# Cached-value products of the decode attention: from VectorE (multiply and add, then a column sum) to TensorE between two units' tiles, with the head norms one unit later

## The chip, the cores and the metric

The kernel runs on one core of a Trainium2 chip. The metric is the device time of one execution in microseconds; the number before is the median of 3 runs.

## The reference, cut to what matters

One step of a one-layer hybrid decoder trunk for 512 prompt tokens and 8 sample (decode) tokens, all in float32, d_model 2048, 16 heads of 64, 256 cached positions. The part that the change touches is the attention of the 8 sample tokens over their cached keys and values:

```python
def dilated_attention_sample(q, k_new, v_new, cache_k, cache_v, rel_bias):
    ...
    for d in DILATIONS:
        ...
        s = jnp.einsum('bshd,bsjhd->bshj', q, kg, ...) * scale + bias
        ...
        e = jnp.exp(s - m[..., None])
        den = jnp.sum(e, axis=-1)
        o = jnp.einsum('bshj,bsjhd->bshd', e, vg.astype(jnp.float32)) / den[..., None]
    ...
    return merge_dilations(outs, maxes, dens)

def mix_inputs(x, g_mix, w_in, q_norm, k_norm):
    n = rms_norm(x, g_mix)
    proj = n @ w_in
    q, k, v, hc, bc, cc = jnp.split(proj, SPLITS, axis=-1)
    q = rms_norm(q.reshape(hs), q_norm)
    k = rms_norm(k.reshape(hs), k_norm)
    return q, k, v.reshape(hs), cc * hc, bc
```

Around it: a banded attention of the prompt tokens, a short convolution, an output projection, SwiGLU (d_ff 5632) and a gated per-layer input.

## The kernel before

Prompt and sample tokens stand side by side as 520 columns (T), features on the 128 partitions. A float32 product is made of three reduced-precision ones: each operand is split into a high part (ScalarE, `whi`) and a low part (VectorE, `wlo`), and TensorE does hi x hi, hi x lo, lo x hi. A *unit* is a block of weights of 8 tiles of 128 x 128; `unit()` runs 8 x 3 x 2 products of 260 columns over it. Weights land in two buffers and are split into four, so ScalarE's split number u + 4 waits for TensorE's end of unit u, and VectorE's for ScalarE's.

The input projection goes by head pairs: `pair(at, j, a)` runs 12 units (g = 0 to 11; v, k, q, h, C, B, two units each) for pair j, and behind each unit `attention(a, g)` does a piece of the attention of the pair before, a = j - 1, and `heads(j, a, g)` a piece of the norms, transposes and convolution of pair j. The first pair has no attention, the next seven turns are a loop, and the attention of the last pair runs behind the units of the output projection of the convolution part (`attention(KA - 1, i - 1)` behind unit i, i = 1 to 12). No scheduler reorders anything: each engine follows its own written list, in which VectorE and ScalarE begin every g with the split of unit g + 4, and semaphores tie the lists.

What concerns the change, in one turn:

- Sample attention. g = 1 to 3: cached keys `kv` times q on VectorE. g = 5 to 7: scores to rows, softmax, and back to columns: `p_cols` holds the probabilities, positions on the partitions, 16 columns (8 samples x 2 heads), for each of two blocks of 128 positions. The cached values then land in `kv` (one 128 x 128 tile for each sample and block). At g = 7 VectorE multiplies them by the probabilities (L1332, one for each block) and adds the two blocks (L1335). At g = 9 TensorE sums over positions with 8 products against a column of ones (L618) into PSUM bank `BANK_D`. VectorE starts `out_s` with the new token's part at g = 8 (L1337), adds the sums at g = 10 (L1344) and copies both heads' halves into `hid` (L1348); `s_out` counts these four steps.
- Head norms. ScalarE squares k (g = 7) and q (g = 8), TensorE sums over each head with `spread_sum(headsum, sq)` (L542; k at g = 8, q at g = 9), ScalarE takes the root (L905), VectorE inverts and scales in `norm_head` (L1456, L1458), ScalarE copies high parts (L951, L955, L930), VectorE makes the low parts (L1424, L1368). `s_qk2` tells TensorE that they are there; it waits for it ahead of the first scores (L586) of the next turn, at g = 0.
- `spread_sum` writes 2 x 260 columns: 260 at the start of bank `BANK_S` and 260 at the end of `BANK_D`, so that they stay clear of the sample results at the start of `BANK_D`:

```python
    aux_sum = (aux.rearrange("p b f -> p (b f)")[:, 0:2 * (1024 - HALF)]
               .rearrange("p (h t) -> p h t", h=2)[:, :, 0:HALF])
```

- g = 10: the convolution's taps (L1436 to L1441) and `v_lo` on VectorE, transposes of v on TensorE (L639, L641) with ScalarE's copies (L968 to L973). g = 11: transposes of k (L649 to L652), which wait for `s_out` of L1344. GpSimd squares finished tiles of `hid` (L1791, L1793) and issues the stores and the loads of the cache.

## Time and profile before

| | before |
|---|---|
| median of 3 runs | 2599.34 us (2598.85 to 2600.37) |
| the profiled execution, its own time | 2599.34 us |
| its span, first to last instruction | 2597.4 us |
| TensorE busy | 2521.3 us, 97% |
| VectorE busy | 1789.1 us, 69% |
| ScalarE busy | 929.5 us, 36% |
| GpSimd busy | 364.4 us, 14% |
| mean granted clock of TensorE | 0.989 |

The span is what the profiler saw; the time of the execution is 1.9 us longer. A busy engine is one whose instructions run, pipelined matmuls with modelled ends included. In a row of the timeline the first number is the start, the second the length of the instructions that were merged into it (their count is the last item), and brackets hold the idle time ahead of them with what ended it. The loop over pairs lies between some 60 and 750 us of the span, the attention of the last pair between 750 and 830.

### The profile page before, as it was taken

The numbers are of one execution on the slowest core, as the hardware profiler recorded it, in microseconds if no ns is written. First come the engines' busy times: TensorE is split into PE (matmuls) and PEld (weight loads), VectorE is DVE, ScalarE is ACT, GpSimd is POOL, SyncE is SP. The second block draws the span as 40 slices with busy tenths as digits, with TensorE's granted clock in tenths as the row PEclk, the third lists the DMA queues.
The fourth block names the chain that finished last, engine by engine and source line by source line (L and its number), as shares of the span: only waits on it lengthen the run. The fifth ranks groups of instructions, "written<-read, shape, count | busy, mean of one in ns | idle before, by whom it ended". The sixth has DMA issues, their size and how long they took to land. (4 is left out here: it accounts for less than half of the span.)

```text
span 2597.4 us, 52610 instructions
## 1 busy us (share of the span) xinstructions
PE 2521.3 (97%) x20676; PEld 2501.0 (96%) x20676; DVE 1789.1 (69%) x2182; ACT 929.5 (36%) x1256; POOL 364.4 (14%) x387
## 2 busy tenths in 40 slices
PE   6999999999989989999999999999999999999998
PEld 5989999999989989999999999999999999999998
DVE  6557777777786889988889888898533322455332
ACT  3333333333342334444444444444322211232221
POOL 5111101110121440000000000000000000142111
PEclk8999999999999989999999999999999999999999
DMA  5734333433344444445444454444655543233331
GB/s 148 213 104 122 105 105 105 128 102 110 101 124 131 118 122 115 131 114 153 130 122 130 121 153 130 113 130 130 223 191 175 158 140 115 80 93 97 106 109 57
DMA packets 482064, 328.30 MB, mean 126 GB/s; under 512 B 19399, under 2 KB 458219, under 8 KB 480969
## 3 DMA queue, kind: packets, MB, share of 16 engines
q1 hardware_dynamic: 449296, 248.38, 34.1%
q0 software_dynamic: 28960, 75.33, 9.0%
q10 hardware_dynamic: 3744, 3.74, 0.5%
q8 instruction: 40, 0.66, 0.1%
q14 instruction: 24, 0.19, 0.0%
HBM read 286.80 MB, written 44.91 MB: 128 GB/s over the span
## 5 line engine op out<-in xcount | busy, mean ns | idle before, releaser
L1254 DVE TENSOR_TENSOR wlo<-wraw,whi 128x1024 fp32r<-128x1024 f32 (+1 forms) x276 | 333.8, 1209 | 404.5 <-ACT whi L901 404.0
L901 ACT ACTIVATE whi<-wraw 128x1024 fp32r<-128x1024 f32 (+1 forms) x276 | 285.2, 1033 | 681.6 <-PE acc L536 593.4
L755 PE MATMUL acc<-xb_hi,whi 128*128 128x260 f32 x1232 | 349.5, 284 | 10.2 <-DVE xb_lo L1608 10.2
L756 PE MATMUL acc<-xb_lo,whi 128*128 128x260 f32 x1232 | 349.6, 284 | 0.0
L755 PE MATMUL acc<-xa_hi,whi 128*128 128x260 f32 x1232 | 349.0, 283 | 0.6 <-DVE wlo L1560 0.6
L757 PE MATMUL acc<-xb_hi,wlo 128*128 128x260 f32 x1232 | 349.2, 283 | 0.0
L756 PE MATMUL acc<-xa_lo,whi 128*128 128x260 f32 x1232 | 348.8, 283 | 0.0
L757 PE MATMUL acc<-xa_hi,wlo 128*128 128x260 f32 x1232 | 348.8, 283 | 0.0
L532 PE MATMUL acc<-slots_a,whi 128*128 128x260 f32 x1536 | 316.3, 288 | 3.7 <-DVE slots_a L1262 3.5
L536 PE MATMUL acc<-slots_a,wlo 128*128 128x260 f32 x1536 | 310.6, 284 | 0.0
L534 PE MATMUL acc<-slots_a,whi 128*128 128x260 f32 x1536 | 309.0, 282 | 0.0
L532 PE MATMUL acc<-slots_b,whi 128*128 128x260 f32 x1408 | 287.7, 286 | 4.6 <-DMA slots_b<-f_dram 2.9
L536 PE MATMUL acc<-slots_b,wlo 128*128 128x260 f32 x1408 | 285.2, 284 | 0.0
L534 PE MATMUL acc<-slots_b,whi 128*128 128x260 f32 x1408 | 283.5, 283 | 0.0
L1086 ACT ACTIVATE whi<-wraw 128x1024 fp32r<-128x1024 f32 x176 | 186.4, 1059 | 235.5 <-PE acc L757 122.7
L1560 DVE TENSOR_TENSOR wlo<-wraw,whi 128x1024 fp32r<-128x1024 f32 x176 | 215.5, 1225 | 71.0 <-ACT whi L1086 69.0
L532 PEld LDWEIGHTS acc<-slots_a,whi 128*128 128x128 f32 x1536 | 239.5, 190 | 5.7 <-DVE slots_a L1262 4.2
L755 PEld LDWEIGHTS acc<-xb_hi,whi 128*128 128x128 f32 x1232 | 233.3, 189 | 11.3 <-DVE xb_lo L1608 8.6
L534 PEld LDWEIGHTS acc<-slots_a,whi 128*128 128x128 f32 x1536 | 238.7, 190 | 0.0
L536 PEld LDWEIGHTS acc<-slots_a,wlo 128*128 128x128 f32 x1536 | 236.5, 189 | 0.0
L755 PEld LDWEIGHTS acc<-xa_hi,whi 128*128 128x128 f32 x1232 | 232.9, 189 | 0.9 <-DVE wlo L1560 0.8
L757 PEld LDWEIGHTS acc<-xb_hi,wlo 128*128 128x128 f32 x1232 | 233.0, 189 | 0.0
(300 smaller groups left out, 5192.4 us busy)
## 6 DMA issues: line engine op xcount, KB each, us to landing
wraw<-in_w_in SPq DMA_DIRECT2D x96, 512.0 KB, 4.0
blocks<-in_w_gate SPq DMA_DIRECT2D x88, 512.0 KB, 6.3
blocks<-in_w_up SPq DMA_DIRECT2D x88, 512.0 KB, 5.9
wraw<-in_w_down SPq DMA_DIRECT2D x48, 448.0 KB, 3.7
wraw<-in_w_out SPq DMA_DIRECT2D x32, 512.0 KB, 4.0
wraw<-in_w_ple_gate SPq DMA_DIRECT2D x32, 512.0 KB, 4.0
slots_b<-f_dram SPq DMA_DIRECT2D x28, 520.0 KB, 4.7
f_dram<-sig_t POOLq DMA_DIRECT2D x22, 520.0 KB, 3.2
```

The source lines that it names most:

```text
L532: mm(acc[:, slot, h, 0:HALF], w_h, x[:, 0, h * HALF:(h + 1) * HALF], start=begin, stop=False)
L534: mm(acc[:, slot, h, 0:HALF], w_h, x[:, 1, h * HALF:(h + 1) * HALF], start=False, stop=False)
L536: done = mm(acc[:, slot, h, 0:HALF], w_l, x[:, 0, h * HALF:(h + 1) * HALF], start=False, stop=end)
L755: mm(to, w_h, hi[:, n, X_OF[u], :], start=p == 0, stop=False)
L756: mm(to, w_h, lo[:, n, X_OF[u], :], start=False, stop=False)
L757: done = mm(to, w_l, hi[:, n, X_OF[u], :], start=False, stop=p == KP2 - 1)
L901: on(whi[:, u % HILO, 0:width], wraw[:, u % RAW, 0:width], ACT.Copy).then_inc(s_whi, 1)
L1086: on(whi[:, w % HILO, :], source, ACT.Copy).then_inc(s_whi, 1)
L1254: V.tensor_tensor(wlo[:, u % HILO, 0:width], wraw[:, u % RAW, 0:width], whi[:, u % HILO, 0:width].bitcast(F32), ALU.subtract).then_inc(s_w ...
L1560: V.tensor_tensor(wlo[:, w % HILO, :], source, whi[:, w % HILO, :].bitcast(F32), ALU.subtract).then_inc(s_wlo, 1)
```

## The change

`p_cols` and the cached values now meet on TensorE. `cached_values(a, n)` is called in front of tile n of unit 9 (unit 10 of the output projection for the last pair); for n = 0 to 3 it issues four plain float32 products, for two samples and both blocks of positions, with the 128 x 128 tile of values as weights and the sample's two probability columns as the moving side, accumulated over the blocks. 16 products replace the 8 with a column of ones, and VectorE's two multiplies and the add go. All steps of `out_s` move to g = 9, and its add reads 16 columns of `BANK_D` in place of 8. `spread_sum` now uses the first 260 columns of `BANK_D`. So the k head sum moves to g = 9 and waits for `s_out` at its last step, the q head sum moves to g = 10, the wait for `s_out` at g = 11 goes, and the norms on ScalarE and VectorE move with them: k to g = 9, q to the end of g = 10, behind `v_lo` on VectorE and behind the copy of `vhi` on ScalarE.

```diff
--- before.py
+++ after.py
@@ -329,8 +329,7 @@
     def acc_of(slot):
         return acc[:, slot, :, 0:HALF]
 
-    aux_sum = (aux.rearrange("p b f -> p (b f)")[:, 0:2 * (1024 - HALF)]
-               .rearrange("p (h t) -> p h t", h=2)[:, :, 0:HALF])
+    aux_sum = aux[:, BANK_S:BANK_D + 1, 0:HALF]
 
 
     landed = [sem(f"unit_landed{i}") for i in range(RAW)]
@@ -371,7 +370,6 @@
         sem("row_step"), sem("row_exponentials"), sem("prob_columns"), sem("cached_values_weighted"),
         sem("sample_step"))
 
-    s_wv = sem("cached_values_times_prob")
     s_nsum, s_nroot, s_ninv = sem("norm_summed"), sem("norm_root"), sem("norm_rstd")
     l_res = [sem(f"residual_landed{i}") for i in range(2)]
     s_h = sem("h_tile_summed")
@@ -539,7 +537,7 @@
         def spread_sum(lhs, tile):
 
             for h in range(2):
-                done = mm(aux_sum[:, h, :], lhs[:, :], tile[:, h * HALF:(h + 1) * HALF], start=True, stop=True)
+                done = mm(aux[:, BANK_S + h, 0:HALF], lhs[:, :], tile[:, h * HALF:(h + 1) * HALF], start=True, stop=True)
             return done
 
         def products(out, hi, lo, rhi, rlo, begin, end):
@@ -548,7 +546,7 @@
             return mm(out, lo, rhi, start=False, stop=end)
 
 
-        def attention(a, g, final=False):
+        def attention(a, g):
             if g in (3, 5, 7, 9):
                 pair_of = (g - 3) // 2
                 q0 = pair_of % 2 * 2
@@ -610,28 +608,31 @@
                     done = nc.tensor.transpose(aux[:, BANK_D, t * 2 * DEC:(t + 1) * 2 * DEC],
                                                row[:, t * P:(t + 1) * P], ident[0:2 * DEC, 0:2 * DEC])
                 done.then_inc(s_str, 1)
+        def cached_values(a, n):
+
+            if n == 0:
+                pe.wait_ge(s_pc, a + 1)
+                pe.wait_ge(l_vc, 16 * a + 16)
+            if n < DEC // 2:
+                for b in (2 * n, 2 * n + 1):
+                    for t in range(KCACHE):
+                        done = mm(aux[:, BANK_D, 2 * b:2 * b + 2], kv[:, KCACHE * b + t, :],
+                                  p_cols[:, t, 2 * b:2 * b + 2], start=t == 0, stop=t == KCACHE - 1)
+                if n == DEC // 2 - 1:
+                    done.then_inc(s_spv, 1)
+
+
+        def heads(j, a, g):
             if g == 9:
-                if not final:
-                    pe.wait_ge(s_root, 2 * a + 3)
-                pe.wait_ge(s_wv, 3 * a + 3)
-                for b in range(DEC):
-                    done = mm(aux[:, BANK_D, b:b + 1], kv[:, KCACHE * b, :], ones[:, 0:1], start=True, stop=True)
-                done.then_inc(s_spv, 1)
-
-        def heads(j, a, g):
-            if g == 8:
                 if a is not None:
                     pe.wait_ge(s_biased, 8 * a + 8)
-                    pe.wait_ge(s_pc, a + 1)
-                else:
-                    pe.wait_ge(s_nroot, N_X)
+                    pe.wait_ge(s_out, 4 * a + 4)
                 pe.wait_ge(s_sq, 2 * j + 1)
                 spread_sum(headsum, sq).then_inc(s_ssq, 1)
-            if g == 9:
+            if g == 10:
                 pe.wait_ge(s_root, 2 * j + 1)
                 pe.wait_ge(s_sq, 2 * j + 2)
                 spread_sum(headsum, sq).then_inc(s_ssq, 1)
-            if g == 10:
                 if a is not None:
                     pe.wait_ge(s_pt2, 8 * a + 8)
                     pe.wait_ge(s_o, 2 * a + 2)
@@ -641,8 +642,6 @@
                     done = nc.tensor.transpose(aux[:, BANK_T, b * P:(b + 1) * P], v_t[:, b * P:(b + 1) * P], ident[:, :])
                 done.then_inc(s_nat, 1)
             if g == 11:
-                if a is not None:
-                    pe.wait_ge(s_out, 4 * a + 2)
                 pe.wait_ge(s_natsb, 5 * j + 2)
                 pe.wait_ge(s_qk, 2 * j + 1)
                 pe.wait_ge(s_u, j + 1)
@@ -663,7 +662,8 @@
                     pe.wait_ge(s_cp0, 5)
                 unit(at, g, mixed, range(g % 2 * KU, (g % 2 + 1) * KU), n % 2, g % 2 == 0, g % 2 == 1,
                      (s_x, g * KU + 1) if a is None and g < 2 else None,
-                     transpose_later if a is None and g == 0 else None)
+                     transpose_later if a is None and g == 0 else
+                     (lambda n: cached_values(a, n)) if a is not None and g == 9 else None)
                 if a is None and g == 4:
                     pe.wait_ge(s_xt, KT)
                     pe.wait_ge(s_sqs, SQ_X)
@@ -720,7 +720,8 @@
         at = Span(U_CONV)
         for i in range(KT):
             pe.wait_ge(s_read, T_CONV + i - 1)
-            unit(at, i, mixed, range(KC), i % 2, True, True, (s_x, KT + 1) if i == 0 else None)
+            unit(at, i, mixed, range(KC), i % 2, True, True, (s_x, KT + 1) if i == 0 else None,
+                 (lambda n: cached_values(KA - 1, n)) if i == 10 else None)
             if i == 0:
                 pe.wait_ge(s_sqs, SQ_CONV)
                 pe.wait_ge(s_root, 2 * KA)
@@ -730,7 +731,7 @@
             if i == 1:
                 pe.wait_ge(s_nroot, N_CONV)
             if 1 <= i <= PAIR_UNITS:
-                attention(KA - 1, i - 1, final=True)
+                attention(KA - 1, i - 1)
             if i == 14:
                 pe.wait_ge(s_sqs, SQ_ATTN)
                 spread_sum(ones, acc_attn).then_inc(s_nsum, 1)
@@ -936,7 +937,7 @@
                     act.wait_ge(s_ssq, 2 * j)
                 act.wait_ge(s_read, 6 * j + 3)
                 on(sq[:, :], k_t[:, :], ACT.Square).then_inc(s_sq, 1)
-            if g == 8:
+            if g == 9:
                 act.wait_ge(s_ssq, 2 * j + 1)
                 if a is not None:
                     act.wait_ge(s_qk, 2 * j)
@@ -954,12 +955,9 @@
                     rows = slice((1 - e) * HD, (2 - e) * HD)
                     done = on(k_hi2[rows, e, :], k_t[e * HD:(e + 1) * HD, 0:SEQ], ACT.Copy)
                 done.then_inc(s_khi2, 1)
-            if g == 9:
+            if g == 10:
                 act.wait_ge(s_ssq, 2 * j + 2)
                 root_of(qk_rstd, HD).then_inc(s_root, 1)
-                if not last:
-                    q_hi(j, a is None)
-            if g == 10:
                 act.wait_ge(s_nat, 2 * j + 1)
                 if a is not None:
                     act.wait_ge(d_v, 16 * j)
@@ -971,6 +969,8 @@
                     act.wait_ge(s_pv, 4 * a + 4)
                 act.wait_ge(s_natsb, 5 * j + 1)
                 on(vhi[:, :, :], v_nat[:, :, :], ACT.Copy).then_inc(s_vhi, 1)
+                if not last:
+                    q_hi(j, a is None)
             if g == 11:
                 act.wait_ge(s_nat, 2 * j + 2)
                 if a is not None:
@@ -1262,7 +1262,7 @@
             return V.scalar_tensor_tensor(mixed(m)[:, 1, :], source, cols[:, gain:gain + 1],
                                           mixed(m)[:, 0, :].bitcast(F32), ALU.mult, ALU.subtract)
 
-        def attention(a, g, final=False):
+        def attention(a, g):
             if 1 <= g <= 8:
                 c = g - 1
                 w = (c % QB + 1) * P
@@ -1326,41 +1326,27 @@
             if g == 7:
                 dve.wait_ge(s_str, 2 * a + 2)
                 V.tensor_copy(p_cols.rearrange("p t c -> p (t c)"), aux[:, BANK_D, 0:3 * 2 * DEC]).then_inc(s_pc, 1)
+            if g == 9:
                 dve.wait_ge(s_pc, a + 1)
-                dve.wait_ge(l_vc, 16 * a + 16)
-                for t in range(KCACHE):
-                    V.tensor_tensor(cached(t), cached(t), p_cols[:, t, :].rearrange("p (b e) -> p b e", b=DEC)
-                                    .unsqueeze(3).broadcast_to([P, DEC, 2, HD]), ALU.mult).then_inc(s_wv, 1)
-                dve.wait_ge(s_wv, 3 * a + 2)
-                V.tensor_tensor(cached(0), cached(0), cached(1), ALU.add).then_inc(s_wv, 1)
-            if g == 8:
                 V.tensor_tensor(out_s[:, :, :], qkv_s[:, 2, :].unsqueeze(2).broadcast_to([P, DEC, 2]),
                                 p_cols[:, KCACHE, :].rearrange("p (b e) -> p b e", b=DEC), ALU.mult).then_inc(s_out, 1)
-            if g == 10:
                 dve.wait_ge(s_out, 4 * a + 1)
                 dve.wait_ge(s_spv, a + 1)
-                if not final:
-                    dve.wait_ge(s_root, 2 * a + 4)
                 V.tensor_tensor(out_s[:, :, :], out_s[:, :, :],
-                                aux[:, BANK_D, 0:DEC].unsqueeze(2).broadcast_to([P, DEC, 2]), ALU.add).then_inc(s_out, 1)
+                                aux[:, BANK_D, 0:2 * DEC].rearrange("p (b e) -> p b e", b=DEC), ALU.add).then_inc(s_out, 1)
                 dve.wait_ge(s_out, 4 * a + 2)
                 for e in range(2):
                     V.tensor_copy(hid[e * HD:(e + 1) * HD, a, SEQ:T], out_s[e * HD:(e + 1) * HD, :, e]).then_inc(s_out, 1)
-
-        def cached(t):
-            return kv.rearrange("p (b t) (e d) -> p t b e d", t=KCACHE, e=2)[:, t, :, :, :]
 
         def keys_times_q(e):
             part = kv.rearrange("p (b t) f -> p b t f", t=KCACHE)[:, 4 * e:4 * e + 4, :, :]
             return V.tensor_tensor(part, part, aux[:, BANK_D, :].rearrange("p (b f) -> p b f", b=4)
                                    .unsqueeze(2).broadcast_to([P, 4, KCACHE, P]), ALU.mult)
 
-        def norm_q(j, a):
+        def norm_q(j):
 
             norm_head(q_t, ROWS["q"], 2 * j + 1)
             V.tensor_copy(qkv_s[:, 0, :], q_t[:, SEQ:T]).then_inc(s_cols, 1)
-            if a is not None:
-                dve.wait_ge(s_out, 4 * a + 1)
             V.tensor_copy(qkv_s[:, 2, :], v_t[:, SEQ:T]).then_inc(s_cols, 1)
             dve.wait_ge(s_qkhi, 2 * j + 2)
             for e in range(2):
@@ -1412,9 +1398,6 @@
                 scaled(gate_t[:, :], 0, rstd).then_inc(s_read, 1)
                 dve.wait_ge(s_read, 6 * j + 5)
                 V.tensor_tensor(u_t[:, 2:2 + T], conv[:, :], gate_t[:, :], ALU.mult).then_inc(s_u, 1)
-                if not last:
-                    norm_q(j, a)
-            if g == 8:
                 norm_head(k_t, ROWS["k"], 2 * j)
                 V.tensor_copy(qkv_s[:, 1, :], k_t[:, SEQ:T]).then_inc(s_cols, 1)
                 dve.wait_ge(s_qkhi, 2 * j + 1)
@@ -1441,6 +1424,8 @@
                     V.scalar_tensor_tensor(conv[:, SEQ:T], old[:, :, t], tap(t), conv[:, SEQ:T],
                                            ALU.mult, ALU.add).then_inc(s_tap, 1)
                 v_lo(j)
+                if not last:
+                    norm_q(j)
             if g == 11:
                 dve.wait_ge(s_unit, 12 * j + 12)
                 scaled(gate_t[:, :], 1, rstd).then_inc(s_read, 1)
@@ -1502,7 +1487,7 @@
 
         at = Span(U_CONV)
         conv_lo(KC - 1)
-        norm_q(KA - 1, KA - 2)
+        norm_q(KA - 1)
         for i in range(KT):
             m = (KA + i) % KT
             split(at, i + HILO)
@@ -1519,7 +1504,7 @@
             dve.wait_ge(l_res[i % 2], 16 * (i // 2 + 1))
             V.tensor_tensor(hid[:, m, :], act_t[:, :], res[:, i % 2, :], ALU.add).then_inc(s_h, 1)
             if 1 <= i <= PAIR_UNITS:
-                attention(KA - 1, i - 1, final=True)
+                attention(KA - 1, i - 1)
             if i < KA - 1 or i == 11:
                 t = min(i, KA - 1)
                 dve.wait_ge(s_xhi, KT + KC + t + 1)
```

## Rows read from the trace of the kernel before

**Rows 1.** Busy time by stage in a steady turn; columns named in the first line.
```profile
core 0: us, PE busy (x) PEld busy (x) DVE busy (x) ACT busy (x) POOL busy (x), PEclk, DMA share, GB/s
250.00:345.00 95.00, 93.97 (x777) 92.40 (x776) 69.53 (x113) 34.91 (x62) 13.66 (x15) 1.00 0.41 116
```

**Rows 2.** What TensorE waited for, the waits that concern the loop over pairs.
```profile
PE aux L574 <- DVE prob L1293: 7.3, 2, 6.3
PE acc L532 <- DVE slots_c L1262: 7.1, 3, 3.0
PE aux L649 <- DVE hid L1348: 6.2, 6, 1.0
```

**Rows 3.** One turn in order of time, TensorE: start, us, what, count.
```profile
616.45 0.51 PE L532 MATMUL acc<-slots_c,whi 128*128 128x260 f32 x2
616.79 0.41 PE L534 MATMUL acc<-slots_c,whi 128*128 128x260 f32 x2
...
622.32 0.60 PE L574 MATMUL aux<-ident,prob 128*128 128x128 f32 x4
622.75 1.04 PE L542 MATMUL aux<-tmp,headsum 128*128 128x260 f32 x4
623.44 0.60 PE L532 MATMUL acc<-slots_a,whi 128*128 128x260 f32 x2
...
629.39 0.28 PE L546 MATMUL aux<-pthi,vhi 128*128 128x256 f32 x1
...
630.78 1.84 PE L618 MATMUL aux<-ones,kv 128*128 128x1 f32 x16
...
633.25 0.59 PE L532 MATMUL acc<-slots_c,whi 128*128 128x260 f32 x2
...
639.20 0.27 PE L639 MATMUL aux<-ident,v_t 128*8 128x128 f32 x1
...
646.70 0.27 PE L649 MATMUL aux<-ident,k_t 128*8 128x128 f32 x1 [1.04 <-DVE hid L1348]
...
653.18 0.22 PE L586 MATMUL aux<-k_hi,q_both 128*128 128x128 f32 x1
```

**Rows 4.** The same turn, ScalarE: the split behind unit 8.
```profile
622.51 1.06 ACT L901 ACTIVATE whi<-wraw 128x1024 fp32r<-128x1024 f32 x1 [2.38 <-PE acc L536]
```

**Rows 5.** The same turn, VectorE.
```profile
620.47 2.36 DVE L1332 TENSOR_TENSOR kv<-kv,p_cols 128x1024 f32<-128x1024 f32 x2
...
631.96 2.78 DVE L1424 TENSOR_TENSOR k_lo<-k_t,k_hi 64x512 fp32r<-64x512 f32 x4 [1.13 <-ACT k_hi L951]
634.77 1.23 DVE L1254 TENSOR_TENSOR wlo<-wraw,whi 128x1024 fp32r<-128x1024 f32 x1
636.03 0.69 DVE L1275 COPY hid<-aux 64x512 f32 x1
...
638.11 3.39 DVE L1456 RECIPROCAL tmp<-tmp 128x520 f32<-128x520 f32 x1
...
643.64 1.39 DVE L1368 TENSOR_TENSOR q_both<-q_t,q_both 64x512 fp32r<-64x512 f32 x2 [1.04 <-ACT q_both L931]
...
646.51 0.36 DVE L1348 COPY hid<-out_s 64x8 f32 x2
646.91 0.49 DVE L1436 TENSOR_SCALAR tmp<-u_t,cols 128x520 f32<-128x520 f32 x1
...
651.59 1.22 DVE L1254 TENSOR_TENSOR wlo<-wraw,whi 128x1024 fp32r<-128x1024 f32 x1
```

**Rows 6.** The first pair, VectorE: first tap and the split behind the taps.
```profile
123.13 0.64 DVE L1436 TENSOR_SCALAR tmp<-u_t,cols 128x520 f32<-128x520 f32 x1
...
126.14 1.22 DVE L1254 TENSOR_TENSOR wlo<-wraw,whi 128x1024 fp32r<-128x1024 f32 x1
```

**Rows 7.** The first pair, ScalarE: the copy of k.
```profile
135.73 0.60 ACT L980 ACTIVATE v_nat<-aux 128x512 f32<-128x512 f32 x1 [11.11 <-DMA out_v_prompt<-v_nat]
```

**Rows 8.** Stretches behind and around idle time of TensorE; PEclk is its granted clock.
```profile
141.00:145.00 4.00, 3.86 (x18) 3.86 (x19) 3.26 (x8) 0.88 (x3) 2.30 (x1) 0.50 0.61 173
...
751.00:754.00 3.00, 0.55 (x6) 0.41 (x4) 2.97 (x2) 2.34 (x2) 0.00 (x0) 1.00 0.61 174
```

## The prediction, on record ahead of the result

> **What bounds the kernel now.** I first read the page and the table by stage. In a steady turn of the loop over head pairs TensorE is busy for 93.97 us of 95 while VectorE has 69.53 [rows 1]: TensorE is the bound, and it never idles by more than a few per cent. So work taken off VectorE can only pay through the few idle places of TensorE, and the next view is therefore what TensorE waited for [rows 2]. Of its idle time, three groups lie in or just behind the loop: 6.2 us in 6 waits of the key transposes (L649) for VectorE's sample output, 7.3 us at L574 (6.3 us of it once, in the first turn of the loop), and 7.1 us at the first unit of the output projection. That is all the lighter VectorE could give back. The third view is one turn in order of time, on TensorE [rows 3], ScalarE [rows 4] and VectorE [rows 5]. The reader should look there at what starts after what, since the change moves work by one or two units. I call a unit's start and end by TensorE's starts, and E the moment when unit 9 ends (629.39, the first L546 behind it).
>
> **The change part by part.** (1) VectorE loses two products and an add over the 1024-element cached values, in each of 8 pairs: 2.36 us for the two [rows 5] and about 1.2 for the add, 3.6 us a pair. TensorE waited for none of it: the next operand split of VectorE still came in time. Worth nothing by itself.
>
> (2) TensorE's 8 one-column products a pair become 16 two-column products, four each in front of the first four tiles of unit 9 (of unit 10 of the output projection for the last pair). The 8 are 16 records between 630.78 and 632.48, where the q head sum starts: 1.70 us by the starts, 0.106 us a record [rows 3]; that 632.48 is 633.25 less the 0.77 us which the head sum takes behind them. One or two columns make no difference where 128 columns of weights are loaded for each. So 32 records take 3.40 us. Each group also ends in a change from plain float32 to the wide products: such a pair starts 0.34 us before the next (616.45 to 616.79), an ordinary one 0.24 (unit 10, 48 products in 5.95 us): 0.10 each, 0.4 for four. Bounds: from 2.8 us, if some weight loads hide under the wide products, to 4.2 with 0.2 us a change (the L532 pair at 623.44 lasts 0.60 us). Net of the 1.70: +2.1 us a pair.
> The Trainium skill ("TensorE: Matmul & The Clock Gate", "Back-to-back issue gap") gives about 81 ns for a narrow matmul in a sustained stream. By that 32 passes would be 2.6 us, and the sum about 6 us less over 8 pairs; the row with 0.106 us decides.
>
> (3) The k head sum moves from behind unit 8 to behind unit 9, the q head sum from 9 to 10. Two head sums remain, so TensorE's own work is equal. Unit 9 now starts at 622.75, not 623.44, takes 5.8 + 3.8 us, and E becomes 632.3: 2.9 us later.
>
> (4) The k head sum now writes over the bank that held the sample results, so it waits for all four steps of the sample output. In VectorE's order they stand behind the split of unit 13's weights. The wait is thus a chain from E: ScalarE starts its split 0.19 us after a unit's end (622.32 to 622.51) and takes 1.06 [rows 3, 4], VectorE starts its own at E+1.3 and the head copy L1275 1.26 us later (634.77 to 636.03), E+2.5; it takes 0.7; then four small operations of 0.17 to 0.18 us (the last two are 0.36 [rows 5]) with one handover, about 0.9. So the signal is out at E+4.1 and TensorE goes on at E+4.3. It has had only the value products, 1.39 us (629.39 to 630.78). New idle time: 2.9 us in each of 7 turns. Behind the head sum on TensorE's queue stand unit 10 and everything after it. Bounds: 2.3 (if the small steps overlap) to 3.6.
>
> (5) The key transposes no longer wait for the sample output: -1.0 us in 6 turns [rows 2].
>
> (6) Two norms move on VectorE: k from unit 8's time to 9's, q from 9's to behind the convolution taps of 10. VectorE will idle in units 8 and 9, and then has everything in a row. From E: the k head sum, 1.04 us long, ends at E+5.3, the root on ScalarE at E+6.0 (0.6 us, estimated from its 1.06 for 1024 elements; gate and u are done by E+5.8, with 636.03 to 638.11 less the copy's 0.7). From the start of the reciprocal to the start of the low parts there are 5.53 us (638.11 to 643.64, with ScalarE's copies in it; the same for k): E+11.5. The four k parts, 2.8 (631.96 to 634.77): E+14.3. Split 14, 1.2: E+15.5. Taps and vlo: 4.68 us in this turn (646.91 to 651.59), but 3.0 in the first (123.13 to 126.14 [rows 6]). The difference is GpSimd's squares, which run beside them here; in the changed kernel these start at E+4.1, beside gate and u. I take 3.0: E+18.5. The q norm, 5.53: E+24.1. Two q parts, 1.39: E+25.5, at TensorE E+25.7. TensorE needs them for the first scores, behind unit 12. It arrives at 1.39 + 2.9 + 0.69 (k head sum) + 5.95 (unit 10) + 0.69 (q head sum) + 6.46 (v transposes and unit 11: 639.20 to 646.70 less 1.04 idle) + 6.48 (transposes and unit 12) = E+24.6. So a second wait of about 1.1 us. Before, the way from E to the scores was 23.8 us (629.39 to 653.18). A turn therefore grows by 2.9 + (25.7 - 23.8) = 4.8 us. VectorE is then late for nothing else: split 15 is done at E+26.7, the split of 16 at about E+29.5, the first probabilities near E+31.5, just when unit 13 ends at E+31.7.
>
> (7) The ends. The first turn (no attention behind pair 0) has no wait of (4), but the chain of (6) is as long, and TensorE would wait some 4 to 6 us before the first scores. It already idles 6.3 us one unit later, since ScalarE waits 11.11 us for the store of v before it can copy k [rows 7]; that store is issued 0 to 1.4 us later. One idle time swallows the other: +1 us, between 0 and 6. The last turn has no q norm in it; VectorE's taps and the operand split that TensorE then waits for move by between 2.9 and 4.8 us: +4. The last pair's cached values, in the output projection: +2.1, with no wait at their end.
>
> Sum: 6 x 4.8 + 1 + 4 + 2.1 = 36 us. The profiled execution took 2599.34 us, a span of 2597.4 with 1.9 around it, and it is the median of the runs. 2599.3 + 36 = 2635 us, slower by 1.4%.
>
> **The rivals.** *The clock falls as well.* After 6.3 us of idle time, the clock was 0.50 (the 1.2 GHz level) from 141 to 145, four microseconds worth 2.0; after the 2.7 us idle inside 751 to 754 it stayed at 1.00 [rows 8]. My 2.9 us lies just above. For it: the narrow products ahead add little activity. Against: 1.1 us of the loss is given back at the second wait. 2 us less 1.1, plus a slower head sum of 0.5: +1.4 a turn, +10: 2645. The Trainium skill ("TensorE: Matmul & The Clock Gate", "HAM oscillation") says that an idle gap that comes back each turn can throttle the engine each turn; by rows 8 it would do so only for the longer gap.
> *VectorE's chain is longer.* GpSimd's squares lengthen gate and u, or the taps as now (1.7 us): 7 x 1.7 = 12 us more, 2647.
> *Only TensorE's part counts.* The second wait is absent, as the chain is 1 us shorter: 6 x 1.1 + 1 less, 2627; with the low bound of (2) too, 2620.
> *The other side: the narrow products hide.* If their weights load wholly under the wide products, 1.70 us x 8 = 13.6 are saved, with (5) 6.2 more. It only decides if the wait of (4) is under 2.8 us a turn; the chain there is three engines in a row, so with 2.9 it would end near no change. With the sample steps done in time it would be 2599 - 20 = 2580. Nothing in the trace shows records at no cost.
> *VectorE's relief pays for it.* It would have to remove the 7.3 and 7.1 us of rows 2. The first hangs on a store, the second on the same chain, now longer.
>
> **How the numbers follow.** Forecast as summed 0.50; clock 0.13; longer chain 0.15; only TensorE's part 0.13; hidden products or a relief 0.09, of which 0.05 ends faster. A measurement here tells about 0.2%, 5 us. Faster 0.05, same 0.04, slower 0.91. The range takes in both bounds of (2), the absent second wait and the two longer cases: 2616 to 2654.
>
> **What would show it.** L618's successor with 256 records and about 3.4 us a pair; unit 9 about 9.6 us long; a wait of the head sum (L542) for the sample output's copy, 7 times and near 2.9 us; L649's wait for it gone; a wait of the first scores (L586) for the q parts of about 1 us; turns 4.8 us longer; the clock in the loop at 1.00. It would be wrong if the sample steps get ahead of the split, if the records cost far less than 0.1 us between wide ones, or if the clock falls.

## The result, and the profile after

The changed kernel takes 2641.78 us (median of 4 runs, 2640.83 to 2642.21) against 2599.10 us before (4 runs, 2598.55 to 2600.37). The ratio is 1.0164, with a 95% interval of 1.0147 to 1.0179: slower by 1.6%, 42.7 us where 36 were forecast. The profiled execution's span is 2638.7 us, with a mean clock of 0.986 (before 2597.4 and 0.989).

First the waits of TensorE (releaser, then us in total, times, longest us), beside [rows 2]:

```profile
PE aux L540 <- DVE hid L1339: 19.9, 7, 2.9
...
PE acc L530 <- DVE slots_c L1262: 6.0, 2, 3.0
...
PE aux L584 <- issue: 4.3, 5, 2.3
...
PE aux L648 <- ACT small_nat L967: 3.0, 1, 3.0
...
PE aux L572 <- DVE prob L1293: 1.0, 1, 1.0
```

The forecast wait is there, 7 times and 2.9 us long. The old wait of the key transposes for the sample output is gone, and so are the 6.3 us which the first turn idled at L574 (now L572). The groups of TensorE that the change touches (busy us, mean ns of one, idle ahead):

```profile
L540 PE MATMUL aux<-tmp,headsum 128*128 128x260 f32 x64 | 21.7, 472 | 19.9 <-DVE hid L1339 19.9
L619 PE MATMUL aux<-p_cols,kv 128*128 128x2 f32 x256 | 30.4, 241 | 0.0
```

One turn on TensorE in order of time (start us, us, what), to be held against [rows 3]; its E is 658.49:

```profile
648.73 0.60 PE L572 MATMUL aux<-ident,prob 128*128 128x128 f32 x4
649.16 0.95 PE L619 MATMUL aux<-p_cols,kv 128*128 128x2 f32 x8
649.98 0.48 PE L530 MATMUL acc<-slots_a,whi 128*128 128x260 f32 x2
...
650.78 0.95 PE L619 MATMUL aux<-p_cols,kv 128*128 128x2 f32 x8
...
658.49 0.28 PE L544 MATMUL aux<-pthi,vhi 128*128 128x256 f32 x1
...
662.90 2.10 PE L540 MATMUL aux<-tmp,headsum 128*128 128x260 f32 x4 [2.86 <-DVE hid L1339]
...
671.17 1.04 PE L540 MATMUL aux<-tmp,headsum 128*128 128x260 f32 x4
672.05 0.27 PE L640 MATMUL aux<-ident,v_t 128*8 128x128 f32 x1
...
678.35 0.27 PE L648 MATMUL aux<-ident,k_t 128*8 128x128 f32 x1
...
685.26 0.30 PE L584 MATMUL aux<-k_hi,q_both 128*128 128x128 f32 x1 [0.33 <-issue]
```

Three things are to be seen. Unit 9 lasts from 649.16 to 658.49, 9.33 us (forecast 9.6). A narrow group starts 1.62 us before the next, of which 0.82 are its 8 records; eight ordinary tiles of 0.72 would be 5.76, so the four groups cost 3.57. The signal of the sample output comes at E+4.41 (forecast E+4.3). And the k head sum takes 2.10 us, where the q head sum takes 1.04: the same work on a slower clock. VectorE in the same turn, beside [rows 5]:

```profile
659.78 1.23 DVE L1254 TENSOR_TENSOR wlo<-wraw,whi 128x1024 fp32r<-128x1024 f32 x1 [7.93 <-ACT whi L902]
661.03 0.69 DVE L1275 COPY hid<-aux 64x512 f32 x1
...
662.29 0.36 DVE L1339 COPY hid<-out_s 64x8 f32 x2
...
663.42 1.11 DVE L1400 TENSOR_TENSOR u_t<-tmp 128x520 f32<-128x520 f32 x1
665.67 3.40 DVE L1441 RECIPROCAL tmp<-tmp 128x520 f32<-128x520 f32 x1 [1.14 <-ACT tmp L906]
...
671.21 2.78 DVE L1407 TENSOR_TENSOR k_lo<-k_t,k_hi 64x512 fp32r<-64x512 f32 x4 [1.13 <-ACT k_hi L952]
...
675.16 0.48 DVE L1419 TENSOR_SCALAR tmp<-u_t,cols 128x520 f32<-128x520 f32 x1
...
678.25 3.40 DVE L1441 RECIPROCAL tmp<-tmp 128x520 f32<-128x520 f32 x1
...
683.77 1.39 DVE L1354 TENSOR_TENSOR q_both<-q_t,q_both 64x512 fp32r<-64x512 f32 x2 [1.06 <-ACT q_both L932]
```

VectorE idles 7.93 us ahead of the split (the work taken off it has turned into idle time), and then runs the forecast row: split, head copy, samples, k norm, taps, q norm. The q parts end at E+26.7. In the turn that starts at 318.32 the clock stayed up and the head sum took its full-speed time:

```profile
387.65 1.14 PE L540 MATMUL aux<-tmp,headsum 128*128 128x260 f32 x4 [2.85 <-DVE hid L1339]
```

There the reciprocal starts at E+6.22 instead of E+7.18, and the scores at E+25.82 instead of E+26.77. The last view is the clock (length, busy us with counts of PE, PEld, DVE, ACT, POOL, then PEclk, DMA share, GB/s), beside [rows 8]:

```profile
386.00:391.00 5.00, 3.35 (x24) 3.24 (x25) 4.51 (x8) 1.13 (x2) 2.70 (x2) 1.00 0.87 258
477.00:482.00 5.00, 3.24 (x11) 2.86 (x12) 3.55 (x8) 1.10 (x2) 2.68 (x2) 0.66 0.78 236
662.00:666.00 4.00, 3.10 (x10) 2.73 (x11) 2.62 (x6) 0.97 (x2) 2.67 (x2) 0.59 0.74 226
791.00:795.00 4.00, 3.64 (x21) 3.64 (x22) 3.93 (x6) 0.00 (x0) 0.54 (x1) 0.68 0.24 67
```

In each of the first three ends one of the 2.86 us waits. In the first the clock stayed at 1.00, in the other two it fell to the 1.2 GHz level for part of the stretch. It fell behind 6 of the 7 waits. It also fell behind a 2.94 us wait at 791.36 after the loop, where the kernel before idled 2.70 and kept 1.00 [rows 8], and behind a 2.95 us wait at 779.22. At that second place the kernel before lost its clock too, 12 us ahead of the wait of [rows 8], in a wait and a stretch that neither the rows nor the prediction mention:

```profile
742.12 0.60 PE L532 MATMUL acc<-slots_c,whi 128*128 128x260 f32 x2 [3.04 <-DVE slots_c L1262]
```

```profile
743.00:746.00 3.00, 3.00 (x12) 2.62 (x12) 2.96 (x2) 0.00 (x0) 1.32 (x3) 0.53 0.50 147
```

**Where the time went.** The first scores of a turn start at 128.72, 223.01, 309.06, ..., 653.18, 751.22 before, and at 134.07, 226.75, 318.32, ..., 685.26, 788.08 after. Of the 41.3 us between the spans, 5.35 arise ahead of the first of these and 1.61 come back in the first turn, where the old 6.3 us of idle time is swallowed. The five turns that follow add 28.34, the last turn 4.78, and what lies behind it 4.4. The turn that kept its clock lasts 90.75 against 86.04 us (+4.7); the one before it 91.57, the three behind it 92.06 to 92.07. Of the 1.32 us between 90.75 and 92.07, 0.95 come from the slow head sum as above (E+26.77 against E+25.82); the other 0.36 lie between the scores and E.

### The profile page after: what moved, and what is told of

It reads as the page before. It is cut to its first block and busy times, and to the rows that moved or that the text cites. A ratio compares the mean times of both kernels' runs of the same rounds, so it can differ in the third digit from the quotient of the medians.

```text
span 2638.7 us, 52815 instructions
## 1 busy us (share of the span) xinstructions
PE 2546.8 (97%) x20804; PEld 2522.9 (96%) x20804; DVE 1754.2 (66%) x2158; ACT 929.6 (35%) x1256; POOL 362.7 (14%) x387
## 5 line engine op out<-in xcount | busy, mean ns | idle before, releaser
L532 PE MATMUL acc<-slots_a,whi 128*128 128x260 f32 x1536 | 309.3, 283 | 0.0
L532 PE MATMUL acc<-slots_b,whi 128*128 128x260 f32 x1408 | 282.8, 282 | 0.0
L532 PEld LDWEIGHTS acc<-slots_a,whi 128*128 128x128 f32 x1536 | 239.3, 190 | 0.0
```

Of the source, the lines that this page charges most:

```text
L532: mm(acc[:, slot, h, 0:HALF], w_h, x[:, 1, h * HALF:(h + 1) * HALF], start=False, stop=False)
```

## The experiments

Each run shared its chip with runs of the kernel before; ratios are to those, with 95% intervals. A turn is measured from first scores to first scores.

**The products alone.** The kernel before with TensorE's two-column products, in front of tiles 4 to 7 of unit 9; norms, head sums and banks stay.

```diff
-            if g == 9:
...
-                for b in range(DEC):
-                    done = mm(aux[:, BANK_D, b:b + 1], kv[:, KCACHE * b, :], ones[:, 0:1], start=True, stop=True)
+        def cached_values(a, n, final=False):
+            n = n - 4
...
+                for b in (2 * n, 2 * n + 1):
+                    for t in range(KCACHE):
+                        done = mm(aux[:, BANK_D, 2 * b:2 * b + 2], kv[:, KCACHE * b + t, :],
+                                  p_cols[:, t, 2 * b:2 * b + 2], start=t == 0, stop=t == KCACHE - 1)
```

> The kernel before with only the cached-value products moved to TensorE (four groups ahead of tiles 4 to 7 of unit 9); head sums, norms and their PSUM columns stay where they were. Theory (TensorE's own price is 2.1 us a pair, and the rest of the loss comes from the moved norms): the added 2.1 us meet the 1.0 us wait of the key transposes, which ends by VectorE's clock and not TensorE's, so 1.1 us in 6 turns and 2.1 in the two others: about 2610 us. Rival 1 (the products hide under the wide ones): 2599 or less. Rival 2 (TensorE's price is nearly the whole loss): above 2630.

2605.14 us, ratio 1.0027 (1.0015 to 1.0038). A turn takes 86.55 us, +0.51. The four groups' 3.57 less the 1.70 of the old products are +1.87; L649's wait no longer shows, and the turn is 1.36 shorter than that sum. So the products cost less than the 2.1 forecast, and on their own a tenth of what the whole change costs a turn. Over the whole run they cost 6.5 us, where 2610 in all, 11 us, was expected.

**The norms alone.** The changed kernel with the cached values back on VectorE and the eight one-column products behind unit 9.

```diff
-        def cached_values(a, n):
...
+            if g == 9:
+                pe.wait_ge(s_wv, 3 * a + 3)
+                for b in range(DEC):
+                    done = mm(aux[:, BANK_D, b:b + 1], kv[:, KCACHE * b, :], ones[:, 0:1], start=True, stop=True)
```

> The changed kernel with the cached-value products back on VectorE and the 8 products with a column of ones back behind unit 9; head sums, norms and the wait for the sample output stay moved. Theory: unit 9 ends 0.9 us earlier than before the change (one head sum less ahead of it), the head sum waits about 1.3 us, the clock stays up, and the chain from the end of unit 9 to the first scores is 25.7 us against 23.8: 1.0 us a turn, about 2605 us. Rival (the moved norms alone cost what is lost beyond 17 us, 25 us): 2624.

2611.09 us, ratio 1.0046 (1.0029 to 1.0063), 12.4 us more than the kernel before. The turn that kept its clock takes 87.24, +1.2; others 88.1 to 88.5. The expectation of 2605 had the clock staying up; it fell behind 6 of the 7 waits of the head sum, which last 1.12 to 1.18 us. One of them in the timeline of TensorE:

```profile
376.96 2.10 PE L541 MATMUL aux<-tmp,headsum 128*128 128x260 f32 x4 [1.18 <-DVE hid L1337]
```

The clock falls here behind 1.18 us of idle time, where 2.70 us did not bring it down in [rows 8]. What stood directly ahead was different: here the eight one-column products, there none. A wait of 1.46 us behind six transposes of 128 columns or fewer (it ends at 733.82 in the kernel before) kept 1.00 as well.

With the clock up, the two halves give +0.5 and +1.2 a turn, together +4.7; over the whole run 6.5 and 12.4 us alone, 42.7 together. An account by the rows of how they combine: with the norms moved, the way from E to the head sum leads through ScalarE and VectorE. The 1.70 us of products that the other half takes away behind E only lengthens the wait (2.86 - 1.17 = 1.69), and the 1.36 us that came back with the products alone (1.04 of it L649's wait) are already gone. What is left of the products is their full 3.57 us ahead of E: 1.19 + 3.57 = 4.76, against 4.71 measured.

**The k head sum without its wait.** Its second half goes to another bank, so it waits for nothing; the wait for the sample output moves to the q head sum.

```diff
+                    pe.wait_ge(s_pt2, 8 * a + 8)
+                pe.wait_ge(s_sq, 2 * j + 1)
+                for h in range(2):
+                    done = mm(aux[:, (BANK_S, BANK_T)[h], 0:HALF], headsum[:, :], sq[:, h * HALF:(h + 1) * HALF],
+                              start=True, stop=True)
+                done.then_inc(s_ssq, 1)
+            if g == 10:
+                if a is not None:
                     pe.wait_ge(s_out, 4 * a + 4)
-                pe.wait_ge(s_sq, 2 * j + 1)
-                spread_sum(headsum, sq).then_inc(s_ssq, 1)
-            if g == 10:
```

> The changed kernel with the second half of the k head sum in a bank that is free then, so that it does not wait for the sample output (ScalarE takes its root in two halves). Theory (VectorE's chain from the end of unit 9 to the first scores decides): the wait of 2.9 us at the head sum goes, but a wait of about 3.4 us before the first scores takes its place; only the 1.5 us by which VectorE starts its reciprocal earlier are gained a turn: about 2632 us. Rival (each wait of TensorE counts in full): 7 x 2.9 us less, 2621 us.

2641.76 us, ratio 1.0169 (1.0152 to 1.0186): nothing is gained, where 10 us were expected. TensorE's waits, and the first scores of the turn whose E is 663.07:

```profile
PE aux L584 <- issue: 26.4, 7, 3.8
```

```profile
688.63 0.30 PE L584 MATMUL aux<-k_hi,q_both 128*128 128x128 f32 x1 [3.78 <-issue]
```

3.78 is what the changed kernel waits at its two places in the turn that kept its clock, 2.85 and 0.92. The scores start at E+25.56, there at E+25.82, and each turn lasts 92.07 to 92.09 us. So the end of the turn hangs on VectorE's chain, and idle time in front of it only changes its place. The expected gain came from an earlier start of the reciprocal; it starts at E+5.96, only 0.26 sooner than in the changed kernel's turn with the clock up. And the fall of the clock now lies behind the scores, so that the way from the scores to the next E takes 66.53 us, against 64.93 to 65.29 there:

```profile
689.00:693.00 4.00, 4.00 (x24) 4.00 (x24) 3.72 (x6) 2.22 (x2) 3.55 (x6) 0.63 0.59 146
```

**The sample steps ahead of the split.** VectorE runs them before its split of unit 13's weights.

```diff
+                if a is not None and g == 9:
+                    sample_output(a)
                 split(at, g + HILO)
```

> The changed kernel with VectorE's four sample-output steps ahead of the split of unit 13's weights (they have their input some 3 us before unit 9 ends). Theory: the head sum no longer waits and VectorE's own chain is shorter by the steps' 0.9 us and the later root, 2.4 us a turn in all; a wait of 2 to 3 us before the first scores remains: about 2626 us. Rival (the wait at the head sum was the whole loss beyond TensorE's 17 us): 2616 us.

2632.36 us, ratio 1.0128 (1.0111 to 1.0144), 9 us under the changed kernel. The scores start at E+24.72, 1.1 us sooner, and a turn without a fall takes 90.0. A turn with one takes 91.24 to 92.35. The chain got shorter by what was taken out of it. The idle time left over, 2.94 us at the scores with ordinary tiles directly ahead, still cost the clock behind four of six waits in steady turns, which is where most of the excess over the expected 2626 lies.

**The idle time filled.** 23 products that nobody reads stand in front of the wait, so that TensorE stays busy; the chain from E to the scores takes 25.71 us, no longer than before. The changed kernel ran once more on the same chip.

```diff
+                    for n in range(23):
+                        mm(aux[:, BANK_S, 0:2 * P], vhi[:, n % QB, :], pthi[:, n % 3, 0:2, :], start=True, stop=True)
                     pe.wait_ge(s_out, 4 * a + 4)
```

> The changed kernel with 23 products that nobody reads (256 columns each, about 2.7 us together) in TensorE's idle time ahead of the k head sum. Theory (the idle time lets the clock fall, and the slow head sum starts VectorE's reciprocal late): the head sum's four records last 1.04 to 1.14 us in every turn and the turns take 91.1 us in place of 91.1 to 92.1: 3 to 4 us faster than the changed kernel, about 2638 us. Rival (the clock costs nothing, since the second wait takes it in): no difference, 2642 us.

> The changed kernel once more, on the chip of its neighbours: 2642 us by every theory. In its profile the first turn of the loop starts about 1.5 us earlier than in the kernel before, and the clock falls behind most of the waits at the k head sum.

2633.21 us (2630.61 to 2635.13), ratio 1.0127 (1.0112 to 1.0143), against 2640.3 (2634.65 to 2643.88), 1.0155 (1.0141 to 1.0169). More work on TensorE, 7 us less time. Every one of the seven k head sums now takes 1.14 us, as here behind the added products:

```profile
566.14 2.87 PE L630 MATMUL aux<-pthi,vhi 128*128 128x256 f32 x23
569.04 1.14 PE L540 MATMUL aux<-tmp,headsum 128*128 128x260 f32 x4
```

From the second scores to the seventh each turn lasts 91.00, 0.25 more than the changed kernel's turn with the clock up: 65.29 us from the scores to E, where that one has 64.93. Why I can't say. From the first scores to the last it is 650.37 us against 653.68 in the rerun's profile: 3.3 us for the clock in the loop. Another 2.8 lie behind it, and they are not all the clock's. There the changed kernel waits twice and its clock falls twice. The filled kernel loses its clock at the first of these waits alone, and for twice as long (the rerun has 0.66 over the five us from 778):

```profile
774.00:780.00 6.00, 5.65 (x22) 5.26 (x23) 4.87 (x6) 1.52 (x3) 2.56 (x3) 0.50 0.37 115
...
786.00:790.00 4.00, 3.52 (x29) 3.52 (x30) 3.93 (x6) 1.18 (x1) 0.54 (x1) 1.00 0.22 67
```

Its second wait is then 1.59 us instead of 2.94, and the clock stays at 1.00 behind it. A slow TensorE that comes late to a wait may be what shortens it; no run separates this.

**Without the wait of L649's group.** The kernel before, with the wait for the sample output taken out ahead of the key transposes. They don't write the bank of that output, and what next writes it stands behind a later step of VectorE.

```diff
             if g == 11:
-                if a is not None:
-                    pe.wait_ge(s_out, 4 * a + 2)
```

> The kernel before without the key transposes' wait for the sample output at g = 11 (what it guards is written again only at g = 1 of the next turn, behind another wait on VectorE that comes later in VectorE's list). Theory (these six waits of 1.0 us are all that VectorE's load costs TensorE in a turn): 6 us less, 2593 us. Rival (the wait moves to the next semaphore): 2599 us.

2595.61 us, ratio 0.9984 (0.9975 to 0.9993). A turn takes 85.17 (-0.87); 0.2 us of the wait come back one unit later.

**The products alone, without that wait.** The first experiment with the same edit.

> The products on TensorE with the norms in place (as in e1) and without the wait at g = 11. Theory: nothing waits any more, TensorE's work grows by 2.1 us in 8 pairs and 6 us of waits are gone: 2599 + 17 - 6 = 2610 us, the same as e1. Rival (the relieved VectorE lets TensorE gain more elsewhere): 2600 us or less.

2606.59 us, ratio 1.0028 (1.0016 to 1.0040), 86.55 a turn as in the first. In that kernel TensorE waits for nothing in a steady turn any more, and it is 11 us slower than the one above, 1.38 a turn: VectorE's relief pays for none of it. Of the 0.5 between 1.38 and 1.87, 0.2 is the wait that the longer unit covers; 0.3 I can't account for.

**The store of v sooner.** The kernel without the wait, and the store of the first v issued ahead of four of the seven bias stores.

```diff
-        for n in range(1, KA):
-            pool.wait_ge(s_unit, 7 + min(n, 4))
+        for n in range(1, 4):
+            pool.wait_ge(s_unit, 7 + n)
             store_skew(2 * n, 2 * n + 2)
...
+        store_rows(0, late_skews)
```

> The kernel before without the key transposes' wait (as e6), and with four of the seven bias stores of the first pair issued behind the store of v instead of ahead of it. Theory: the store of v lands some 6 us earlier, so ScalarE copies k earlier, the 6.3 us wait of TensorE in the first turn of the loop goes for the most part and the clock does not fall there: 5 to 7 us less than e6, about 2590 us. Rival (the store of v is late for the weight loads and not for the bias stores): 2595 us.

2593.30 us, ratio 0.9976 (0.9967 to 0.9985), ahead of both kernels. It is the lowest ratio of all, though its interval overlaps that of the kernel without the wait (0.9975 to 0.9993), so that what the order of the stores adds is not settled. 2590 was expected. ScalarE's waits of the first turn show why it isn't more, beside [rows 7]:

```profile
126.79 0.60 ACT L978 ACTIVATE v_nat<-aux 128x512 f32<-128x512 f32 x1 [2.26 <-DVE vlo L1372]
...
142.55 1.06 ACT L899 ACTIVATE whi<-wraw 128x1024 fp32r<-128x1024 f32 x1 [9.18 <-DMA wraw<-in_w_in]
```

The wait for the store is gone, and ScalarE now waits 9.18 us for a weight transfer a unit later; TensorE's 6.3 us at L574 became 5.2.

**Both, with the products.**

> e7 (products on TensorE, norms in place, no wait of the key transposes) with the same order of stores. Theory: TensorE's own 1.9 us in 8 pairs is what parts it from f1, so 11 to 15 us above it, about 2602 us. Rival (the relieved VectorE is worth something once the first turn's wait is gone): at or below f1.

2604.28 us, ratio 1.0023 (1.0013 to 1.0032), 11 us above the kernel it extends, as expected.

**The narrow groups twice.** The changed kernel, each group of eight products issued two times.

```diff
-                for b in (2 * n, 2 * n + 1):
+                for b in (2 * n, 2 * n + 1, 2 * n, 2 * n + 1):
```

> The changed kernel with each group of cached-value products issued twice (the second time gives the same values over again). Theory (all of it lies ahead of the end of unit 9, where VectorE's chain starts, and nothing behind it can give back): 3.4 us in 8 pairs, 27 us more than the changed kernel, about 2669 us. Rival (part of the 3.6 us is the four changes between kinds of products and not the products): 5 to 15 us more, 2647 to 2657 us.

2710.49 us, ratio 1.0426 (1.0410 to 1.0442), mean clock 0.964: 69 us above the changed kernel instead of 27. Neither theory had that. In the timeline of one unit 9 the third and fourth groups take nearly twice as long as the first two:

```profile
693.49 1.84 PE L619 MATMUL aux<-p_cols,kv 128*128 128x2 f32 x16
695.20 0.48 PE L530 MATMUL acc<-slots_a,whi 128*128 128x260 f32 x2
...
696.00 1.84 PE L619 MATMUL aux<-p_cols,kv 128*128 128x2 f32 x16
...
698.85 3.41 PE L619 MATMUL aux<-p_cols,kv 128*128 128x2 f32 x16
702.12 0.78 PE L530 MATMUL acc<-slots_a,whi 128*128 128x260 f32 x2
```

```profile
698.00:712.00 14.00, 14.00 (x69) 14.00 (x68) 0.00 (x0) 0.00 (x0) 1.93 (x2) 0.51 0.22 61
```

TensorE is busy for all 14 us of this stretch and has had no wait ahead of it, and yet its clock is 0.51. Two groups of 16 records came before it.

## Why the prediction came out as it did

The range and the sign held, and most of the steps; one rival that it kept apart was at work together with the forecast case.

- **(1) VectorE's relief is worth 0.** Right: 3.6 us of work became idle time ahead of the split, and in the runs with the products alone TensorE gained nothing from it. One row was misread on the way: the 7.1 us of L532 in [rows 2] are not one place but 2.64 us at 39, ahead of the loop, 1.46 at 734 and 3.04 at 742, the last alone at the first unit of the output projection.
- **(2) Narrow products, +2.1 us a pair.** Near: 0.82 us for 8 records (forecast 0.85), and 0.08 instead of 0.10 for the change behind them (0.80 for the tile, 0.72 without one). +1.87 a pair, 2 us less over eight. The figure of 81 ns that the prediction sets beside this is given in the Trainium skill ("TensorE: Matmul & The Clock Gate", "Back-to-back issue gap") for products of 128 columns; here 8 records of two columns took 0.82 us, 0.103 each.
- **(3), (4) E later by 2.9, a new wait of 2.9.** 2.7 (64.93 us from the scores at 318.32 to E, 62.24 before), and 2.80 to 2.86 seven times. Right in place, number and size.
- **(5) L649's wait gone.** Right. Taken alone it is worth 0.87 a turn.
- **(6) The chain, 25.7 us from E to the scores.** 25.8 where the clock stayed up, and the second wait 0.92 instead of 1.1. Within it one term was small by 0.4: the u product took 1.11 us instead of 0.70, beside GpSimd's squares. The taps took 3.09 (forecast 3.0, before 4.68). A turn with its clock costs 4.7 against 4.8. The bank experiment confirms the build: without the first wait, the second takes it all.
- **(7) The ends.** The first turn cost less: 5.35 - 1.61 = 3.7 up to the second scores, where 1 + 4.8 = 5.8 were in the sum; these 2.1 us hide a part of what the clock added. The last turn cost 4.8 for 4. Behind the loop it is 4.4 for 2.1, with a wait of 2.94 for 2.70 and the fallen clock behind it.
- **The rival "the clock falls as well"** was put apart at a chance of 0.13 and +10 us. This is the step that failed: the sum held a turn at clock 1.00 to be the rule, and six of seven waits were followed by a fall. Its price was near: +1.4 a turn forecast, 0.8 to 1.3 measured, 4.8 us over the five middle turns against the turn that kept its clock, or 3.5 against the filled kernel's 91.00. The filled kernel is 7 us faster in all, not all of it by the clock; the forecast was short by 6.7. The prediction held 2.9 us of idle time against one wait of 2.7 that had kept the clock [rows 8]. The same trace has the wait of 3.04 us at 742.12, behind ordinary tiles, with the clock at 0.53 behind it. So the 2.9 us lay between a wait that kept the clock and one that lost it, and 0.13 was too low a chance. The length alone doesn't settle it either: in the products alone without L649's wait, 3.03 us at 748.24 kept 1.00, and in the norms-alone kernel 2.07 us at 753.75, also behind ordinary tiles, was followed by a fall. The narrow products, which the prediction named without giving them weight, do count where they stand directly ahead: there 1.12 to 1.18 us were followed by a fall 6 times in 7, and the doubled groups show the fall with no idle time at all. For the changed kernel itself, whose narrow groups end five tiles before E, it is not shown that they matter, since 2.94 us at the scores, far from them, cost the clock as well when the samples ran first.
- **The rival "VectorE's chain is longer"** was true for 0.4 us of its 1.7, and the chain was shorter elsewhere. **"Only TensorE's part counts"** fell with the bank experiment: removing TensorE's wait gained nothing.

The Trainium skill ("TensorE: Matmul & The Clock Gate", "HAM oscillation — how this bites in real kernels") says that an idle gap which comes back in every turn can throttle the engine in every turn. The trace agrees for most turns, with 0.59 and 0.66 in the stretches around a 2.86 us gap, and not for the one at 1.00.

Left open: why one turn in seven kept its clock and the others didn't, as their rows look alike up to the wait; and how much of the fall in the changed kernel each of idle time and narrow products brings. A version with the products spread singly over many tiles was not tried.

## What to carry to other kernels

Work moved from an idle engine to the one that is the bound costs its full time there, and what it frees is worth only the waits that end on it. When a handover is moved, follow the whole chain from the last common point (here E) to the next thing the bound engine needs: two edits that cost 0.5 and 1.2 us alone cost 4.7 together, since one had been covering the other's wait. Where an edit puts some 3 us of idle time on TensorE in every turn, or 1.2 us directly behind products of one column, price the clock in as the likely case. Before taking a wait as harmless, look at every wait of its length in the trace and at the clock behind each: here one at 2.70 us kept it and one at 3.04 lost it, 12 us apart.

## What the hardware showed that was not expected

- TensorE's clock fell to the 1.2 GHz level with the engine busy for 14.00 of 14 us, in a stream of ordinary tiles and two-column products in plain float32 (0.51; 16 records and their change took 1.71 us ahead of it, 3.27 in it). Filling the 2.86 us wait of a turn with unread products made a kernel 7 us faster.
- VectorE's operations with two SBUF inputs stretch beside GpSimd's adds and products, others don't: the u product of 128x520 took 1.11 us instead of 0.70, while a reciprocal of the bank experiment, 1.24 us of it beside GpSimd's add, took its usual 3.39. The Trainium skill ("GPSIMD Engine Reference", the table of specifications) says that GpSimd shares its SBUF interfaces with VectorE and collides with its instructions that have two SBUF inputs; the trace agrees.
